# The projection of 64 sample rows as two column ranges at once in the halves of the array

**Trace summary.** How to read it: one execution, slowest core, us unless ns; L and a number is a source line. 1 busy time by engine, 2 the same in 40 slices (tenths; PEclk the granted TensorE clock), 3 DMA queues, 4 the chain that set the end, 5 groups by cost and what they waited for, 6 DMA issues and landing times.

```text
span 1473.9 us, 29400 instructions
## 1 busy us (share of the span) xinstructions
PE 1373.1 (93%) x11340; PEld 932.1 (63%) x11340; DVE 932.9 (63%) x1592; ACT 668.5 (45%) x1499; POOL 604.8 (41%) x554
## 2 busy tenths in 40 slices
PE   7999997887999869997998999999999999999996
PEld 4545553544444436564444888888888888888885
DVE  5787886785778736666478566666666665333333
ACT  6433325655667636664444444444444444321122
POOL 3234434794677621101474344433344431360523
PEclk9999997978999999998999999999999999999998
DMA  9357556000000075774332123333222227996733
GB/s 369 134 193 253 193 179 224 17 1 1 1 1 1 2 288 231 286 262 116 107 115 87 42 75 87 87 87 87 81 69 66 73 83 187 303 260 193 210 141 122
DMA packets 142712, 195.82 MB, mean 133 GB/s; under 512 B 5163, under 2 KB 121359, under 8 KB 139975
## 3 DMA queue, kind: packets, MB, share of 16 engines
q1 hardware_dynamic: 131039, 127.36, 28.4%
q0 software_dynamic: 11520, 67.11, 12.2%
q10 hardware_dynamic: 56, 0.01, 0.0%
HBM read 168.12 MB, written 30.75 MB: 135 GB/s over the span
## 4 chain that ended last, share of the span: by engine, by line
PE 34%; DVE 12%; issue 6%; ACT 5%; DMA 4%; POOL 2%; DVEq 1%; SPq 1%; ACTq 0%; POOLq 0%
PE psum L1971 24%; DVE arena L2398 3%; DMA arena<-in_w_gate 2%; DMA arena<-in_cache_kv_sel,sel_idx 2%; PE psum L1948 2%; PE psum L1220 2%; PE psum L1232 2%; DVE arena L2441 2%; ACT arena L2158 1%; DVE arena L2472 1%; PE psum L1258 1%; DVE arena L2447 1%; ACT arena L2212 1%; PE psum L1280 1%; ACT arena L2196 1%
## 5 line engine op out<-in xcount | busy, mean ns | idle before, releaser
L1971 PE MATMUL psum<-arena 128*128 128x272 f16 x5544 | 647.5, 279 | 7.9 <-DVE arena L2392 5.1
L1971 PEld LDWEIGHTS psum<-arena 128*128 128x128 f16 x5544 | 537.4, 97 | 116.6 <-DVE arena L2392 5.4
L2398 DVE SCALAR_TENSOR_TENSOR arena<-arena 128x512 f16<-128x512 f32 x154 | 139.8, 938 | 124.4 <-ACT arena L2158 124.4
L2909 PE MATMUL psum<-arena 128*128 128x512 f16 (+1 forms) x768 | 150.9, 354 | 0.0
L1130 POOL TENSOR_TENSOR arena<-arena 128x768 f32<-128x768 f32 (+3 forms) x96 | 131.4, 1383 | 5.0
L2665 POOL DMA_INDIRECT arena<-in_cache_kv_cmp,cmp_idx x64 | 78.8, 1231 | 132.3 <-PE psum L2934 96.9
L999 ACT ACTIVATE arena<-psum,arena 128x384 f32<-128x384 f32 (+3 forms) x192 | 104.6, 552 | 53.5 <-DVE arena L1043 23.1
L2909 PEld LDWEIGHTS psum<-arena 128*128 128x128 f16 x768 | 74.0, 97 | 71.8 <-issue 2.9
L1948 PE MATMUL psum<-arena 128*128 128x512 f16 (+1 forms) x432 | 96.6, 383 | 4.1 <-DVE arena L2343 4.1
L943 PE MATMUL psum<-arena 128*128 128x128 f32 x528 | 90.0, 295 | 9.4 <-POOL arena L1130 9.3
L2529 DVE SCALAR_TENSOR_TENSOR arena<-arena 128x1408 f16<-128x1408 f32 x28 | 57.0, 2040 | 62.1 <-ACT arena L2295 62.1
(11 more groups left out here) (309 smaller groups left out, 1929.5 us busy)
## 6 DMA issues: line engine op xcount, KB each, us to landing
arena<-in_w_down SPq DMA_DIRECT2D x40, 704.0 KB, 8.6
ops_dram<-arena SPq DMA_DIRECT2D x44, 272.0 KB, 2.6
arena<-ops_dram SPq DMA_DIRECT2D x4, 2992.0 KB, 11.1
arena<-in_w_gate SPq DMA_DIRECT2D x22, 512.0 KB, 5.2
arena<-in_w_up SPq DMA_DIRECT2D x22, 512.0 KB, 6.6
arena<-in_x_prompt SPq DMA_DIRECT2D x16, 512.0 KB, 4.4
arena<-in_w_in SPq DMA_DIRECT2D x8, 908.0 KB, 11.9
arena<-in_cache_kv_win SPq DMA_DIRECT2D x8, 512.0 KB, 3.3
```

The source lines that it names most:

```text
L1971: ins = pe.matmul(out[:, 0:TC], w[wp][:, k, :], x[xp][:, k, c * TC:(c + 1) * TC], start=(first and k == 0 and i == 0), stop=(k == n_k - 1 ...
L2398: nc.vector.scalar_tensor_tensor(slots[w][name][1], raw_q[name], WS, slots[w][name][0], ALU.mult, ALU.subtract).then_inc(w_low, 1)
L2909: ins = pe.matmul(dst[:, 0:n], hT[s][xp][:, k, :], w_in[wp][:, k, c0:c0 + n], start=(k == 0 and i == 0), stop=(k == KD - 1 and i == 2))
```

**Old kernel.**

- runs, median (lowest to highest): 1474.55 us (1474.14 to 1475.42)
- profiled execution, span: 1473.9 us
- PE busy: 1373.1 us, 93% of the span
- DVE busy: 932.9 us, 63%
- ACT busy: 668.5 us, 45%
- L2909, matmuls of the projection, all tiles but the first: 768, busy 150.9 us
- the sample tile's products, with a block sum among them: from 199.41 to 219 us
- ACT's copies in the sample tile: queries, window keys and gates, other keys, sums, u: 0.60, 0.41, 0.60, 0.39, 0.59 us
- mean granted clock of TensorE over the span: 0.970

**Reference program.**

```python
h = rms_norm(x, g_pre_mix)              # x: rows x 1024
z = h @ w_in                            # w_in: 1024 x 1816
q    = rope(z[:, 0:512])                # 8 query heads of 64
kv_c = z[:, 512:768]                    # compressed branch, k and v
kv_s = rope_k(z[:, 768:1024])           # selected branch
kv_w = rope_k(z[:, 1024:1280])          # window branch
gates = z[:, 1280:1304]
u    = z[:, 1304:1816]                  # input of the pooling group
# cache rows of the compressed branch, weighed and summed over blocks of 32:
summ = einsum('nlcgd,lcd->ncgd', blocks(cache_kv_cmp[page_table]), cmp_pos)
```

**Patch.** For the ninth tile the four products become two calls of `project_sample`, each of which computes two ranges of columns: one with its 64 rows in partitions 0 to 63 of a PSUM bank, the other in partitions 64 to 127. The stationary tile has 64 columns, `hT[...][:, k, 0:NS]`, where it had 128. Queries and u come first, then window keys with gates and the other keys. ScalarE copies in a function of its own, `copies_sample`, in the order queries, u, block sums, keys; DVE therefore waits for the fourth copy ahead of the keys' rotation.

```diff
@@ scalar
-            copies(NT, 0)
+            copies_sample()
+            def copies_sample():
+                t = NT
+                new = slice(0, NS)
+                act.wait_ge(z_done, 4 * t + 1)
+                nc.scalar.activation(qz[new].rearrange("p (j g d) -> p j g d", j=HPG, g=G),
+                                     zq[new].rearrange("p (g j d) -> p j g d", j=HPG, g=G), ACT.Copy, scale=1.0 / WS).then_inc(z_copied, 1)
+                act.wait_ge(z_done, 4 * t + 2)
+                act.wait_ge(u_stored, t * 16 + 16)
+                nc.scalar.activation(uz[new], zq[NS:P], ACT.Copy, scale=1.0 / WS).then_inc(z_copied, 1)
+                act.wait_ge(blocks_summed, 2 * t - 1)
+                nc.scalar.activation(summ[:, t - 1, :], sums_ps, ACT.Copy).then_inc(sums_saved, 1)
+                act.wait_ge(z_done, 4 * t + 3)
+                act.wait_ge(z_saved, t + 1)
+                nc.scalar.activation(zs[new, 2 * KVR:ZKV], zkw[new, 0:KVR + NGATE], ACT.Copy, scale=1.0 / WS).then_inc(z_copied, 1)
+                act.wait_ge(z_done, 4 * t + 4)
+                nc.scalar.activation(zs[new, 0:2 * KVR], zkw[NS:P], ACT.Copy, scale=1.0 / WS).then_inc(z_copied, 1)
+                ...
@@ vector, tile
-                dve.wait_ge(z_copied, 4 * t + 3)
+                dve.wait_ge(z_copied, 4 * t + (4 if t == NT else 3))
@@ tensor
+            def project_sample(s, bank_at, left, right):
+                for k in range(KD):
+                    for i, (xp, wp) in enumerate(((0, 0), (0, 1), (1, 0))):
+                        halves = []
+                        for h, (c0, n) in enumerate((left, right)):
+                            halves.append(pe.matmul(bank(bank_at)[h * NS:(h + 1) * NS, 0:n], hT[s][xp][:, k, 0:NS], w_in[wp][:, k, c0:c0 + n],
+                                                    start=(k == 0 and i == 0), stop=(k == KD - 1 and i == 2)))
+                for ins in halves:
+                    ins.then_inc(z_done, 1)
@@ tensor, tile
+                elif t == NT:
+                    project_sample(s, 0, (0, ATT), (ATT + ZKV, PW))
+                    sum_blocks(t - 2, 1)
+                    project_sample(s, 1, (ATT + 2 * KVR, KVR + NGATE), (ATT, 2 * KVR))
                 else:
                     project(zq, s, 0, ATT)
```

More of the change, by code:

```diff
@@ L2693, in copies @@
             def copies(t, s, ahead=None):
-                if not (isinstance(t, int) and t in (0, NT)):
+                if t:
                     normalise(t + 1, 1 - s)
@@ L2702, in copies @@
                 nc.scalar.activation(zs[:, 2 * KVR:ZKV], zkw[:, 0:KVR + NGATE], ACT.Copy, scale=1.0 / WS).then_inc(z_copied, 1)
-                if not (isinstance(t, int) and t == NT):
-                    high(t + 1, 1 - s)
+                high(t + 1, 1 - s)
                 act.wait_ge(z_done, 4 * t + 3)
@@ L2717, in copies @@
                 act.wait_ge(qT_done, t + 1)
[L2719 to L2723, removed]
+                nc.scalar.activation(qT_half[:, NT - 1 - t, 0, :, :], qT_ps, ACT.Copy, scale=SCALE).then_inc(q_high, 1)
                 act.wait_ge(kT_done, t + 1)
@@ L2728, in copies @@
                 act.wait_ge(uT_done, t + 1)
[L2729 to L2734, removed]
+                nc.scalar.activation(uT[:, :, t * P + HIST:(t + 1) * P + HIST], uT_ps, ACT.Copy).then_inc(uT_saved, 1)
@@ new lines, in copies_sample @@
+            def copies_sample():
[14 more added lines that the diff above has]
+                nc.scalar.activation(zs[new, 0:2 * KVR], zkw[NS:P], ACT.Copy, scale=1.0 / WS).then_inc(z_copied, 1)
+                act.wait_ge(qT_done, t + 1)
+                nc.scalar.activation(qT[:, NT, :, :], qT_ps, ACT.Copy, scale=SCALE).then_inc(qT_saved, 1)
+                act.wait_ge(kT_done, t + 1)
+                nc.scalar.activation(kT_half[:, 0, :, t, :], kT_ps[:, 0:2, :], ACT.Copy).then_inc(k_high, 1)
+                nc.scalar.activation(z_all[:, t, :], zs, ACT.Copy).then_inc(z_saved, 1)
+                act.wait_ge(uT_done, t + 1)
+                nc.scalar.activation(
+                    uT[:, :, HIST + SEQ:PCOL].rearrange("p k (b c) -> p k b c", b=SB)[:, :, :, HIST:HIST + ST],
+                    uT_last_ps[:, :, 0:NS].rearrange("p k (b c) -> p k b c", b=SB), ACT.Copy).then_inc(uT_saved, 1)
```

**After the run.** Run time stayed within half a per cent, up by 0.24%.

The changed kernel takes 1478.03 us, the median of 17 runs (1472.01 to 1481.52); the kernel before, run beside it, 1474.14 us (17 runs, 1471.86 to 1478.85). The ratio is 1.0024 with a 95% interval of 1.0014 to 1.0035: about 3.5 us slower. The runs of the changed kernel lie 9.5 us apart, and its profiled execution (1472.70 us, span 1470.9) is among its fastest, so the two spans are not to be compared; what can be compared is the sample tile, each time counted from the start of its first product (198.32 us here, 199.41 before).

The account below looks back on a forecast made before the run. The prediction took DVE, not PE, to bound the sample tile, so PE's saving of about 8 us counts nothing: 1474.55 + 0.4 (copy order) + 0.5 (clock) = about 1475.4 us, range 1473.2 to 1479.0.

Parts of the forecast that it names:

- the halves overlap: Sample-row projection on PE: two ranges of 512 columns run together, each pair taking about the 5.34 us of one.
- the sum given as evidence: L955's 528 matmuls in two 64-partition halves: 225 us one after the other at 426 ns, PE busy 90.9 us.
- The strongest way to slower that was named: Sample projection's halves run one after the other: first pair 10.7 us, block sum and cache loads 5.3 us later, about 1480 us.
- none of the saved time reaches the end: Sample tile: PE has about 8 us less to do, but DVE, busy 13.45 of 14 us, ends the stretch.
- DVE starts as before: Sample tile: DVE's first rows depend on a block sum behind the first product, which keeps its length; no delay.
- The delay by the copy order: ScalarE saves block sums ahead of keys: keys at about 215.9, where DVE took them at 215.47; 0.4 us later.
- The clock: PE idle from about 211 us: a falling granted clock slows last block sum and first scores; counted as half a microsecond.
- If it falls before the last block sum: Granted clock falling early, near the prompt's start: that sum and the first scores take up to 1.5 us more.
- the part that got 17%: Total time: the outcome slower than the 0.2% bound, chance 17%.
- The two terms together: End of the sample tile: 0.4 us for the later keys plus 0.5 us for the clock, added to 1474.55 us.

**Why the prediction was right on the path and short on the size.**

The main cause of the slowdown is that PE did not bound the sample tile, and that the change added two delays on the path that did. One is ScalarE's new copy order: it saves the block sums ahead of the keys, and DVE waits 1.51 us for keys that have been in PSUM since 210.0 us. The other is the granted clock, which falls to 0.50 in the idle time that the change opens on PE and lengthens the two block sums behind it from 1.07 to 1.94 and 1.93 us. The table has each kernel from the sample tile's first product on. DVE's first weighed block waits for a cache load that was issued ahead of that product; as its landing differs between executions, the first scores are also counted from that block.

| kernel | last block sum | DVE's wait for the keys | first scores after the product | after DVE's first block | first softmax after the product | ratio (95%) | total |
|---|---|---|---|---|---|---|---|
| before | 1.07 us | 0 | 23.99 us | 18.75 us | 26.79 us | 1 | 0 |
| changed | 1.93 | 1.51 us | 26.50 | 20.69 | 29.58 | 1.0024 (1.0014 to 1.0035) | +3.5 us |
| changed, second set of runs | 1.94 | 1.16 | 26.09 | 20.32 | 29.38 | 1.0028 (1.0017 to 1.0038) | +4.1 |
| changed, PE kept busy with 40 unread matmuls | 1.07 | 1.12 | 24.53 | 19.43 | 27.32 | 1.0014 (1.0003 to 1.0025) | +2.1 |
| changed, keys copied before the block sums | 1.94 | 0 | 24.59 | 19.07 | 27.88 | 1.0004 (0.9991 to 1.0017) | +0.6 |
| changed, both of these | 1.07 | 0 | 23.66 | 18.25 | 26.45 | 0.9999 (0.9989 to 1.0009) | -0.1 |
| before, 21 of 24 matmuls of u left out | 1.94 | 0 | 24.64 | 19.08 | 27.93 | 1.0016 (1.0001 to 1.0032) | +2.4 |
| the same, block sums saved before the keys | 1.94 | 0.76 | 26.11 | 20.65 | 29.40 | 1.0023 (1.0009 to 1.0037) | +3.4 |

Point by point:

- **That the halves overlap was right; the sum given as evidence does not show it.** A pair of two ranges takes 5.37 us for 48 matmuls where one range took 5.34 for 24. "TensorE: Matmul & The Clock Gate" of the Trainium skill, Part 3 on packing small matmuls, says that matmuls on different tiles of the array run concurrently; the trace agrees. The forecast took the overlap from other matmuls of the program, whose durations add up to 225 us where PE was busy for 90.9. But the projection's 768 matmuls of the kernel before, which have no halves, add up to 272 us (354 ns each) where PE was busy for 150.9: the recorded durations of matmuls overlap without halves too. The strongest way to slower that was named, two halves one after the other at +5.3 us, did not happen.
- **That none of the saved time reaches the end was right.** PE's products end at 210.0 us instead of 219, and DVE goes on weighing cache rows to the end of the tile. With both delays taken away (keys copied first, PE kept busy with unread matmuls), the first scores came 0.33 us earlier than before and the total did not move (ratio 0.9999); with 4.5 us less PE work and no column halves they came 0.65 us later.
- **That DVE starts as before was right in substance, for another reason.** The forecast let DVE's first rows depend on the block sum behind the first product. They wait for cache loads instead, issued from 197.05 us on, ahead of that product. DVE's first weighed block starts 5.81 us after the first product in the changed kernel (5.77 in its second profile) and 5.24 in the kernel before; the same code with the unread matmuls behind it had 5.10, so the difference is one of the load's landing.
- **The delay by the copy order was forecast at 0.4 us, and that is its size at full clock.** From DVE's first weighed block to the rotation of the keys 12.06 us went by, 1.24 more than before. Of these, 0.87 us are the block sum that the copies wait for, 1.94 us long instead of the 1.07 of the forecast; 0.37 are left for the order. In the second profile it was 0.87 us more, with 0.53 from the sum of 1.60 us and 0.34 left. The order is also what lets the slower sum reach DVE: with the keys copied first, the scores came 1.62 us earlier counted from DVE's first block (19.07 against 20.69), and 1.25 against the second profile.
- **The clock was named but counted at 0.5 us, and this is the term that was mis-sized.** It came to about 2.0 us at the first softmax: 0.87 by the first block sum through the copy order, 0.86 by the last and 0.28 by the first scores (0.53, 0.87 and 0.49 in the second profile). "If it falls before the last block sum" was treated as a chance with up to 1.5 us at stake. It fell before the last sum in all four changed or shortened kernels whose idle time was not filled, and the forecast left out the first of the two sums. Keeping PE busy with unread matmuls gave back 0.9 to 1.3 us at the first scores, though the filler itself held back the first sum by 0.5. The same page of the Trainium skill advises, in "Why this matters for your kernels", against idle gaps between bursts of matmuls, as the clock drops in them; the trace agrees (clock 0.58 from 210 to 223 us, 1.00 with the gap filled).
- **The total.** 1475.4 us was forecast and 1478.03 measured, inside the range of 1473.2 to 1479.0 but a little past the bound of 0.2% within which 78% of the chance was laid (ratio 1.0024, with an interval that begins at 1.0014). So it lies more likely in the part that got 17%, though not by the way that was named for it. The two terms together came to about 2.4 us (2.2 in the second profile) and not to 0.9.

What stays open: the totals of 3.5 and 4.1 us are 0.7 and 1.5 us more than the delay at the first softmax (2.79 and 2.59 us), of which 0.5 to 0.6 is the cache load's landing in these executions. Filling PE's idle time moves the first softmax by 2.1 us and the total by 2.0 without the keys first, and by 1.4 and 0.7 with them. The intervals of the totals are 1.5 to 2.3 us wide to each side, so no later cause is shown, nor is one excluded. The kernels' runs also differ in their mean granted clock over the whole span: 0.970 to 0.971 for the kernel before and for both kernels with the gap filled, 0.965 to 0.967 for the rest.

By the totals, putting the keys first brings more (3.5 us, from +4.1 to +0.6) than keeping PE busy (2.0 us), and by the first scores counted from DVE's first block too (1.25 to 1.62 against 0.89 to 1.26 us), but the totals' intervals overlap. What the totals alone do show is that both together take the loss away: the interval of 0.9989 to 1.0009 lies below both of the changed kernel.

**What to carry to other kernels.**

Before packing matmuls more tightly, look at which engine the stage's last wait ends on: here PE was busy for all of the 14 us from 205 to 219 and yet DVE, busy for 13.45 of them, set the end. An in-order engine that copies for two consumers should copy first what is ready first and waited for; a result that comes from a later PE step, put ahead, holds back everything behind it. And PE time freed ahead of a PE step on the critical path can cost clock on that step, as it did on both block sums here (1.94 and 1.93 us for 1.07): count the step at half speed, or leave the work that fills the gap where it is. When two traces are compared, an early wait for a transfer (0.7 us of spread here) must be told apart from what the edit does.

**What was not expected of the hardware.**

A stationary tile of 64 columns does not load faster than one of 128. The changed kernel's loads in the second set of runs, by duration (minimum, median, maximum in ns):

```profile
L2934 PEld LDWEIGHTS psum<-arena x96: 105/109/110, 199.5 to 210.6; 128*64 128x64 f16 x96
```

The loads of 128 columns of float16 at L2909 take 96 to 99 ns, median 97. The load of half as many columns is 12 ns longer. The sample tile needs 96 loads either way, but now in half the time: 48 loads of 109 ns are 5.2 us of the 5.37 us of a pair, by estimate, so they are only just hidden behind the matmuls and cost next to nothing here (5.37 us against 5.34). "TensorEngine Tiling (Array Packing)" of the Trainium skill lists the fast weight load among what column tiling disables (Restrictions); the two durations agree with that, though no run here isolated it.

The clock does not fall at a fixed distance from PE's last work. In the changed kernel the products end at 210.0 us, and the granted clock is 1.00 until 212 and 0.53 from 212 to 213: it fell about 2 us into the idle time, and the sum at 212.86 runs at 0.50 in full (1.94 us). In the second profile of the same kernel it was still 1.00 until 214.25, 3.1 us after the end of the products, with the block sum under way. In the kernel before the first scores at 223.40 still ran at full clock and the fall came later, at 228 us, in the softmax's waits. So a few microseconds of idle PE, short against the 1474 us of the program, are enough to set the pace of the PE steps just behind them.
